# Eight of a layer's sixteen gate blocks moved from the gated-linear levels to the delta-rule chunk steps

## The diff under test

Of the sixteen gate blocks of a layer, eight stay between the levels (two to a head, so eight quarters to a head), and eight are multiplied in quarters (`gate_piece`) in the opening (eight quarters) and in each of the three pairs (eight quarters each) of the chunk steps. For a PSUM bank to put them in, the turned inverses of both chunks of a pair now share bank 2, and bank 3 goes to the gate blocks. So the turned inverse of the second chunk (`turned(n, k, 1)`) waits until ScalarE has taken that of the first, and the matmuls of steps 0 and 4, which ran interleaved for both chunks, are issued as two separate runs. ScalarE splits and copies the moved blocks out between its takes in the chunk steps, GpSimd makes their low parts there, and the reading back waits on them as before. No arithmetic is added or left out.

```diff
--- before.py
+++ after.py
@@ -30,6 +30,9 @@
 C_RW = 64
 RW_CHUNKS = T // C_RW
 C_HG = 128
+HG_GATES = 8
+PER_HEAD = HG_GATES // QT
+CHUNK_GATES = 16 - HG_GATES
 DN_ALPHA = (2 * DEPTH) ** 0.25
 RW_DECAY = math.exp(-0.5)
 RET_LOG = [math.log(1.0 - 2.0 ** (-5.0 - h)) for h in range(RET_HEADS)]
@@ -228,7 +231,9 @@
             for e in range(2):
                 jobs.add((name, l, n + e) + level, banks[e])
 
-        INVERSE, TURNED = (0, 1), (2, 3)
+        INVERSE, TURNED = (0, 1), (2, 2)
+        for g in range(CHUNK_GATES):
+            jobs.add(("gate", l, g), 3, signalled=False)
         both("sb", 0, banks=(5, 6))
         both("sl", 0, banks=(4, 7))
         both("z", 0, 0, banks=INVERSE)
@@ -437,7 +442,8 @@
 
         def use_of(b):
 
-            return b - sum(n for at, n in groups.values() if at < b) - 2 * (b >= first["ret_in", 0])
+            in_chunks = sum(min(max(b - first["gate", l] - HG_GATES, 0), CHUNK_GATES) for l in range(DEPTH))
+            return b - sum(n for at, n in groups.values() if at < b) - 2 * (b >= first["ret_in", 0]) - in_chunks
 
         def projected(eng, b, turn=0, steps=4):
 
@@ -656,7 +662,10 @@
                     sp.dma_start(v_scr.rearrange("k p t -> p k t"), V_).then_inc(S("v_out"), 16)
                 for m in range(16):
                     blocks_to(b_gate + m + 3)
-                    evacuated(sp, b_gate + m)
+                    if m < HG_GATES:
+                        evacuated(sp, b_gate + m)
+                    else:
+                        evacuated_job(sp, ("gate", l, m - HG_GATES))
                     sp.dma_start(gate_scr[l, m], ST[(b_gate + m) % 2]).then_inc(S(f"gate_out{(b_gate + m) % 2}"), 16)
                 blocks_to(b_br + 4)
                 evacuated_job(sp, ("y", l, RW_CHUNKS - 1))
@@ -723,8 +732,9 @@
             at = 0
             for l in range(DEPTH):
 
-                low_blocks(at, first["gate", l] + 16)
-                at = first["gate", l] + 16
+                in_chunks = first["gate", l] + HG_GATES
+                low_blocks(at, in_chunks + 1)
+                at = first["branch", l] + 2
 
                 def ones(at_tile, n):
                     nc.gpsimd.tensor_copy(heads(tiles(at_tile, n), 64),
@@ -744,13 +754,18 @@
 
                 end_of(0)
                 end_of(1)
+                low(in_chunks + 1)
                 pool.wait_ge(split_lo, SPLITS["hg", l] + 4)
                 ones(19, 1)
-                low_blocks(at, first["branch", l] + 2)
-                at = first["branch", l] + 2
                 for c in range(2, RW_CHUNKS):
+                    if c % 2 == 0:
+                        low(in_chunks + c)
                     job_ready(pool, ("tok", l, c - 2))
                     end_of(c)
+                    if c % 2:
+                        low(in_chunks + c)
+                low(in_chunks + CHUNK_GATES)
+                low(in_chunks + CHUNK_GATES + 1)
             low_blocks(at, blocks)
 
         LRU, LRU_OUT, RET, RET_OUT = (first[k, 0] for k in ("lru_in", "lru_out", "ret_in", "ret_out"))
@@ -996,7 +1011,7 @@
 
                 for t in range(QT):
                     if t:
-                        gate(4 * t - 1)
+                        gate(PER_HEAD * t - 1)
                     level(t, 1)
                     level(t, 2)
                     x = job_ready(act, ("v_turn", l, t))
@@ -1007,7 +1022,7 @@
                     if t == 0:
                         for k in (14, 15):
                             evacuated(act, b_hg + k)
-                    gate(4 * t)
+                    gate(PER_HEAD * t)
                     if t:
                         evacuated_job(act, ("hg_state", l, t - 1))
                     A(decay, hg[:, 4 + t, :], ACT.Exp).then_inc(S("exp_ready"), 1)
@@ -1017,15 +1032,13 @@
                     level(t, 5)
                     if t:
                         hg_root(t - 1)
-                    gate(4 * t + 1)
                     level(t, 6)
                     x = job_ready(act, ("k_turn", l, t))
                     job_read(A(wa[:, :], x, ACT.Copy), ("k_turn", l, t))
                     level(t, 7)
                     if t:
                         high_hg(t - 1)
-                    gate(4 * t + 2)
-                gate(15)
+                gate(HG_GATES - 1)
                 hg_square(3)
                 hg_root(3)
 
@@ -1060,6 +1073,13 @@
                 def values_taken(n):
                     for e in range(2):
                         take(v_tok_rw[e], ("vt", l, n + e))
+
+                def chunk_gate(g):
+
+                    b = b_gate + HG_GATES + g
+                    act.wait_ge(block_used, b + 1)
+                    act.wait_ge(S(f"gate_out{b % 2}"), 16 * (8 * l + (HG_GATES + g) // 2 + 1))
+                    job_read(A(ST[b % 2], aux[jobs(("gate", l, g))[0]][:, :], ACT.Copy), ("gate", l, g))
 
                 def opening():
                     grown(0, 0)
@@ -1069,11 +1089,15 @@
                     turned_inverse(0, 1)
                     tokens_taken(0)
                     grown(0, 2)
+                    values_taken(0)
                     turned_inverse(0, 2)
-                    values_taken(0)
+                    chunk_gate(0)
                     grown(0, 3)
+                    weights(b_gate + HG_GATES + 2)
                     turned_inverse(0, 3)
                     turned_inverse(0, 4)
+                    chunk_gate(1)
+                    weights(b_gate + HG_GATES + 3)
 
                 def pair(i):
                     n, c = 2 * i + 2, 2 * i
@@ -1087,13 +1111,17 @@
                     grown(n, 2)
                     take_y(c)
                     take(u_sb, ("u", l, c + 1))
+                    chunk_gate(2 * i + 2)
                     turned_inverse(n, 2)
+                    weights(b_gate + HG_GATES + 2 * i + 4)
                     grown(n, 3)
                     turned_inverse(n, 3)
                     take_y(c + 1)
+                    tokens_taken(n)
+                    chunk_gate(2 * i + 3)
                     turned_inverse(n, 4)
-                    tokens_taken(n)
                     values_taken(n)
+                    weights(b_gate + HG_GATES + 2 * i + 5)
 
                 def closing(c):
                     take(rhs_sb, ("rhs", l, c))
@@ -2575,7 +2603,7 @@
 
                 def piece(t, i):
 
-                    b, k = b_gate + 4 * t + i // 4, 2 * (i % 4)
+                    b, k = b_gate + PER_HEAD * t + i // 4, 2 * (i % 4)
                     ins = project(b, tiles=(k, k + 1), rows=(k, k + 1), start=(k == 0), stop=(k == 6), open_bank=(k == 0))
                     if k == 6:
                         used(ins)
@@ -2649,36 +2677,28 @@
 
                 for t in range(QT):
                     piece(t, 0)
-                    piece(t, 1)
-                    piece(t, 2)
                     turn_values(t)
                     level(t, 0)
-                    piece(t, 3)
-                    piece(t, 4)
+                    piece(t, 1)
                     level(t, 1)
                     if t:
                         hg_out(t - 1)
-                    piece(t, 5)
-                    piece(t, 6)
+                    piece(t, 2)
+                    piece(t, 3)
                     level(t, 2)
                     if t:
                         hg_square(t - 1)
-                    piece(t, 7)
-                    piece(t, 8)
+                    piece(t, 4)
                     level(t, 3)
-                    piece(t, 9)
                     level(t, 4)
                     turn_keys(t)
-                    piece(t, 10)
-                    piece(t, 11)
+                    piece(t, 5)
                     level(t, 5)
-                    piece(t, 12)
-                    piece(t, 13)
+                    piece(t, 6)
                     level(t, 6)
                     hg_state(t)
-                    piece(t, 14)
                     level(t, 7)
-                    piece(t, 15)
+                    piece(t, 7)
                 hg_out(3)
 
 
@@ -2776,14 +2796,21 @@
                     x = job_open(pe, ("xt", l, n + e, k))[:, 0:256]
                     return x, e == 1 and k in (0, 4), z_one[k][e], of(inverse_turned(n, k, e)), True, True
 
-                def turn_inverse(n, k):
-
-                    names = [("xt", l, n + e, k) for e in range(2)]
-                    if k in (0, 4):
-                        signalled(beside(turned_part(n, k, 0), turned_part(n, k, 1)), *names)
-                    else:
-                        for e in range(2):
-                            signalled(beside(turned_part(n, k, e)), names[e])
+                def turned(n, k, e):
+
+                    signalled(beside(turned_part(n, k, e)), ("xt", l, n + e, k))
+
+                gate_at = [0]
+
+                def gate_piece():
+
+                    g, k = gate_at[0] // 4, 2 * (gate_at[0] % 4)
+                    gate_at[0] += 1
+                    b, name = b_gate + HG_GATES + g, ("gate", l, g)
```

(50 more changed lines are left out.)

## What the kernel has to compute

```python
h = x * (1.0 + scale[:, None]) + shift[:, None]
proj = h @ w_in[l]
p_hg, p_rw, p_gate = jnp.split(proj, [HG_COLS, HG_COLS + RW_COLS], axis=-1)
# gated-linear branch, 4 heads of 128, chunks of 128 steps
o_hg = hgrn2_chunked(q, k_hg, i_val, log_f)            # S_t = diag(f_t) S_{t-1} + k_t v_t^T ; o_t = S_t^T q_t
y_hg = (rms(o_hg) * hg_norm_g[l] * silu(z_hg)) @ w_branch_hg[l]
# delta-rule branch, 8 heads of 64, chunks of 64 steps
# S_t = S_{t-1}(diag(w_t) - kk_t^T (a_t*kk_t)) + v_t^T k_t ; y_t = S_t r_t
y_rw = (group_norm(rwkv7_scan(r, decay, k, v, kk, a)) + bonus) * silu(z_rw) @ w_branch_rw[l]
# gates: 2 x 1024 columns of p_gate, that is sixteen blocks of 128 columns
g_hg, g_rw = jnp.split(p_gate, N_BRANCH, axis=-1)
merged = jax.nn.sigmoid(g_hg) * y_hg + jax.nn.sigmoid(g_rw) * y_rw
x = layer_norm(DN_ALPHA * x + (1.0 + gate_raw[:, None]) * (merged @ w_out[l]), ln_g[l], ln_b[l])
```

## The kernel as it stood

| | |
|---|---|
| median of 3 executions | 1882.11 us (1881.96 to 1889.62) |
| span of the profiled execution, first to last instruction | 1887.7 us |
| TensorE busy | 93% (weight loads 74%) |
| VectorE busy | 59% |
| ScalarE busy | 43% |
| GpSimd busy | 37% |
| chain that ended last: TensorE / issue / VectorE | 65% / 16% / 11% |
| costliest line of that chain | TensorE, projections into `proj`, 40% |

### One profiled run, no edit

How to read it: one execution, slowest core, us unless ns; L and a number is a source line. 1 busy time by engine, 2 the same in 40 slices (tenths; PEclk the granted TensorE clock), 3 DMA queues, 4 the chain that set the end, 5 groups by cost and what they waited for, 6 DMA issues and landing times.

```text
span 1887.7 us, 35833 instructions
## 1 busy us (share of the span) xinstructions
PE 1751.5 (93%) x14760; PEld 1388.1 (74%) x14760; DVE 1105.4 (59%) x1451; ACT 820.4 (43%) x1225; POOL 703.5 (37%) x488
## 2 busy tenths in 40 slices
PE   8999999977998999999977997899997999999996
PEld 7777777766776877777766784766676888888875
DVE  5666687744368118887743465557835445646454
ACT  3433655532534443645532634356825323323332
POOL 2554443310153435633210251443443534344342
PEclk9999999999999999999999998999999999999998
DMA  9772222200431522232200432421243322122232
GB/s 359 264 245 78 89 95 84 91 26 5 168 100 57 174 78 78 90 96 94 81 27 5 168 102 88 156 67 57 78 138 130 92 65 89 59 87 67 69 99 101
DMA packets 63203, 193.26 MB, mean 102 GB/s; under 512 B 5936, under 2 KB 6192, under 8 KB 62672
## 3 DMA queue, kind: packets, MB, share of 16 engines
q1 hardware_dynamic: 63056, 191.10, 30.7%
HBM read 173.25 MB, written 17.83 MB: 101 GB/s over the span
## 4 chain that ended last, share of the span: by engine, by line
PE 65%; issue 16%; DVE 11%; ACT 4%; POOL 4%; POOLq 0%; DVEq 0%; ACTq 0%
PE proj L2426 40%; PE aux L2445 7%; POOL w_lo_sb L710 4%; PE aux L2693 4%; DVE slots_sb L1422 2%; DVE area_sb L1422 2%; DVE slots_sb L1425 1%; PE aux L2606 1%; PE proj L2693 1%; PE aux L3153 1%; PE aux L3159 1%; PE aux L2456 1%; PE aux L2467 1%; PE aux L3150 1%; DVE slots_sb L2116 1%
## 5 line engine op out<-in xcount | busy, mean ns | idle before, releaser
L710 POOL TENSOR_TENSOR w_lo_sb<-w_raw_sb,w_hi_sb 128x512 fp32r<-128x512 f32 x462 | 686.0, 1506 | 1009.9 <-ACT w_hi_sb L797 1009.8
L2426 PE MATMUL proj<-act_hi_sb,w_hi_sb 128*128 128x512 f32 x1480 | 601.1, 406 | 14.8 <-DVE slots_sb L1425 2.9
L2426 PE MATMUL proj<-act_hi_sb,w_lo_sb 128*128 128x512 f32 x1480 | 578.3, 391 | 0.0
L2426 PE MATMUL proj<-act_lo_sb,w_hi_sb 128*128 128x512 f32 x1480 | 576.9, 390 | 0.0
L797 ACT ACTIVATE w_hi_sb<-w_raw_sb 128x1024 fp32r<-128x1024 f32 x231 | 244.3, 1058 | 661.3 <-PE proj L2426 484.6
L2426 PEld LDWEIGHTS proj<-act_hi_sb,w_hi_sb 128*128 128x128 f32 x1480 | 278.3, 188 | 98.4 <-issue 30.1
L2426 PEld LDWEIGHTS proj<-act_lo_sb,w_hi_sb 128*128 128x128 f32 x1480 | 278.6, 188 | 61.6 <-issue 7.7
L2426 PEld LDWEIGHTS proj<-act_hi_sb,w_lo_sb 128*128 128x128 f32 x1480 | 278.1, 188 | 59.9
L2445 PE MATMUL aux<-act_hi_sb,w_hi_sb 128*128 128x512 f32 x336 | 138.1, 411 | 23.9 <-issue 18.2
L1422 DVE TENSOR_TENSOR area_sb<-area_sb 128x256 f32<-128x256 f32 (+1 forms) x180 | 117.6, 697 | 44.7 <-PE aux L2607 28.5
L2693 PE MATMUL aux<-area_sb 64*64 64x64 f32 x4096 | 111.3, 222 | 32.6 <-issue 20.1
(11 more groups left out here) (316 smaller groups left out, 2303.1 us busy)
## 6 DMA issues: line engine op xcount, KB each, us to landing
w_raw_sb<-wall SPq DMA_DIRECT2D x231, 512.0 KB, 3.6
area_sb<-w_ada SPq DMA_DIRECT2D x32, 512.0 KB, 5.5
slots_sb<-w_ada SPq DMA_DIRECT2D x32, 256.0 KB, 7.1
gate_scr<-stage_sb SPq DMA_DIRECT2D x32, 256.0 KB, 2.1
area_sb<-gate_scr SPq DMA_DIRECT2D x8, 1024.0 KB, 9.2
x_scr<-area_sb SPq DMA_DIRECT2D x3, 2048.0 KB, 7.9
area_sb<-x_scr SPq DMA_DIRECT2D x2, 2048.0 KB, 13.6
area_sb<-lru_gates SPq DMA_DIRECT2D x1, 3584.0 KB, 13.3
```

Source lines behind the costliest of these rows:

```text
L710: nc.gpsimd.tensor_tensor(w_lo[:, b % 2, :, :].rearrange("p k n -> p (k n)")[:, half], w_raw[:, b % 2, half], w_hi[:, b % 2, :, :].rearran ...
L2426: ins = MM(bank, w[:, s, k, :], a[:, t, :], start=(start and i == 0), stop=(stop and i == len(terms) - 1))
```

## Expected

TensorE was taken to bound the levels, with VectorE becoming the bound after the change. Levels -36 us and chunk steps +45 us summed to +9, so 1891 us, range 1870 to 1911; slower by over 0.5% had 0.42.

## Timing with the edit

Run time went up by 1.4%.

The changed kernel takes 1911.13 us (median, 1910.14 to 1914.83) where the kernel before, with one more execution beside the three above, takes 1883.57: a ratio of 1.0141, 95% interval 1.0123 to 1.016, so some 27 us slower.

A forecast was written before the change was run, and what follows sets the result against it.

The forecast's parts named there:

- TensorE bounds the levels, and half of its gate work leaves: Levels: TensorE is busy for all 32.54 us of a head and loses 11.1 us of work, leaving 21.4.
- The levels give 18 us a layer, because VectorE becomes the bound with about 3 us of idle a head: Levels: a head takes some 28 us, 4.5 less, as VectorE bounds it; 18 us less a layer, 36 in both.
- VectorE's work stays at 24.76 us a head: Levels: VectorE's busy time of 24.76 us a head is taken as unchanged, so at most 7.8 us a head can go.
- strongest way to the other side: Both stages: VectorE almost without idle time in the levels (-56 us), quarters filling every chunk-step gap (+42), giving 1868 us.
- The chunk steps grow by 22 to 23 us a layer: Chunk steps: 44.5 us of quarters against 24.5 us of idle time, plus turned inverses; 45 us in both layers.
- perhaps 2 a layer: Chunk steps: turned inverses, run apart and through one bank, cost perhaps 2 us a layer.
- The clock stays at full speed in both stages: Levels and chunk steps: TensorE's clock is granted in full in both and should stay so.
- The sum: Both stages: -36 us from levels and +45 from chunk steps give +9, so 1891 us; idle time moves into the levels.

## Review

### Why the forecast had the direction and missed the size

The main cause of the loss: the chunk steps grew by 54.2 us, and the levels, which could have given all of it back, gave back only 25.1, because ScalarE's queue held the exponentials of level 4 behind a gate block that TensorE had not finished. With nothing but that place in the queue changed the kernel took 1880.77 us in place of 1911.13, and the levels of the two layers 97.1 and 97.3 us in place of 111.6 and 114.4. The same change of place in the kernel before left it at 1881.66 us against 1884.1, so the place costs only once half of the gate blocks are gone. With that order put right the move is a draw: the levels -56.7 us, the chunk steps +54.2, and 0.998 of the time before.

Point by point:

- **TensorE bounds the levels, and half of its gate work leaves.** Right. A quarter (six of the 24 matmuls of a gate block) takes 1.39 us there, eight blocks of four quarters 44.5 us a layer; TensorE was busy all of the levels before and for 91.69 of 111.60 us after.
- **The levels give 18 us a layer, because VectorE becomes the bound with about 3 us of idle a head.** This step failed. They gave 13.9 and 11.2 us, 25.1 in place of 36. VectorE did not become the bound: it idled 26.5 of 111.6 us in layer 0, over 6 us a head. The estimate looked at VectorE's waits on TensorE, the ones that a shorter TensorE queue removes, took the exponentials only as something that stays as it is, and did not look at the order of ScalarE's queue. There the split and copy of a head's first gate block stand ahead of the exponentials of level 4. Before the change ScalarE reached that split when the block was already used (it started at 310.31 us without a wait); now VectorE is ready earlier, ScalarE is let go only at 307.55 us, when TensorE has finished the block, and 3.42 us of VectorE's time a head go. The Trainium skill ("Perfetto Trace Analysis", Tensor Engine Instruction) says that "ACT/DVE/GPSIMD are strict FIFO"; the trace agrees, the exponentials started at 309.99 us, though the last of the VectorE operations that make their input ended at 305.28 (303.93 + 1.35), 4.7 us earlier.
- **VectorE's work stays at 24.76 us a head.** This missed, to the good side. It fell too, from 95.97 to 85.12 us, together with GpSimd's beside it (45.06 to 27.13 us), whose low parts of the moved blocks are made in the chunk steps now. That allowed more than the 18 us: with the place in ScalarE's queue put right the levels gave 28.4 and 28.3 us a layer, 56.7 in both, which the forecast had (as 56) only for its strongest way to the other side.
- **The chunk steps grow by 22 to 23 us a layer.** Right in kind, low in size: +26.4 and +27.8, 54.2 us in place of 45. The term that was mis-sized is the quarters' own time. It was taken at the pace of the levels, 1.39 us each and 44.5 a layer. Between the small matmuls each of the 32 quarters of either layer took 1.58 to 1.60 us from its first start to the start of the next matmul (386.81 to 388.41 in the rows below), together 50.8 us a layer, 6.3 more. That is about the whole rise of TensorE's busy time (50.1 us in layer 0, 51.6 in layer 1). Against it 23.7 of the 30.8 us of idle time were filled. With 21 of the 24 matmuls of each moved block left out the stage fell from 142.4 to 120.3 us, so TensorE's own work sets its length; the changed bank and order alone lengthened the stage by 5.2 us in both layers together, where the forecast had perhaps 2 a layer, and the kernel by about 7.
- **The clock stays at full speed in both stages.** In the changed chunk steps the granted clock was full (1.00). Before the change it was not quite full in layer 0's: the rows that were read end at 470 us, and from 474 to 480 us it was 0.50. In the levels it fell to 0.92 and 0.91, after gaps such as the one of 2.17 us, with matmul starts 0.42 us apart (1.2 GHz) in place of 0.23 (2.4 GHz). The Trainium skill ("TensorE: Matmul & The Clock Gate", What's actually happening) describes a clock gate that passes half of the pulses when the engine has been idle; the trace agrees with the two levels. The order of ScalarE's queue alone brought it back to 0.98, so it was a consequence and not the first cause.
- **The sum.** -36 + 45 = +9 and 1891 us were forecast; -25.1 + 54.2 = +29.1 and 1911.13 us came, at the very upper edge of the range given (1870 to 1911), so the direction was forecast and the size was not. Both terms were off in the same direction, 11 and 9 us. The thought behind the sum holds: idle time was not filled but moved, 23.7 us out of the chunk steps and 19.9 us into the levels of layer 0.

A quarter in the chunk steps of the changed kernel, between small matmuls:

```profile
386.20 0.68 PE L2713 MATMUL aux<-area_sb 64*64 64x64 f32 x16
386.81 0.50 PE L2454 MATMUL aux<-act_hi_sb,w_hi_sb 128*128 128x512 f32 x1
387.15 0.39 PE L2454 MATMUL aux<-act_lo_sb,w_hi_sb 128*128 128x512 f32 x1
387.38 0.40 PE L2454 MATMUL aux<-act_hi_sb,w_lo_sb 128*128 128x512 f32 x1
387.62 0.39 PE L2454 MATMUL aux<-act_hi_sb,w_hi_sb 128*128 128x512 f32 x1
387.85 0.40 PE L2454 MATMUL aux<-act_lo_sb,w_hi_sb 128*128 128x512 f32 x1
388.08 0.40 PE L2454 MATMUL aux<-act_hi_sb,w_lo_sb 128*128 128x512 f32 x1
388.41 0.80 PE L2713 MATMUL aux<-area_sb 64*64 64x64 f32 x20
```

Open: how much of the slower levels the lower clock would cost without ScalarE's wait, since the two went together; and why, with the new bank and order alone, the chunk steps of one layer grew by 7.9 us and those of the other shrank by 2.7, of which a shift of the lower clock from one layer to the other is only a part.

### What to carry to other kernels

The orders of all the queues in a stage were set to the pace of the engine that was full. When filler work leaves that stage, walk each in-order queue for an operation that waits for the filler and stands ahead of something critical. Such a place can cost nothing today (changing it in the kernel before moved the time by less than it varies) and 30 us once the full engine is no longer full.

Work moved into another stage's gaps is paid there by its excess over the gaps that it really fills. Here 50.8 us of quarters a layer met 30.8 us of idle time, of which 7.1 stayed open. Take the time of the moved work from how it will run in its new place: cut into single quarters between small matmuls it took 1.59 us a quarter and not 1.39.

### What the runs showed of the hardware

VectorE's operations with two inputs in SBUF last longer while GpSimd computes. The same multiplication of two 128x512 tiles, in the kernel before, with GpSimd at work beside it:

```profile
298.08 1.44 DVE L1422 TENSOR_TENSOR area_sb<-area_sb,spare_sb 128x512 f32<-128x512 f32 x1
...
297.69 2.98 POOL L710 TENSOR_TENSOR w_lo_sb<-w_raw_sb,w_hi_sb 128x512 fp32r<-128x512 f32 x2 [3.53 <-ACT w_hi_sb L797]
```

and in the changed kernel, where GpSimd's work ended at 311.2 us and began again at 326.2:

```profile
322.55 0.68 DVE L1450 TENSOR_TENSOR area_sb<-area_sb,spare_sb 128x512 f32<-128x512 f32 x1
...
308.69 2.49 POOL L719 TENSOR_TENSOR w_lo_sb<-w_raw_sb,w_hi_sb 128x512 fp32r<-128x512 f32 x2 [6.84 <-ACT w_hi_sb L812]
...
326.21 2.99 POOL L719 TENSOR_TENSOR w_lo_sb<-w_raw_sb,w_hi_sb 128x512 fp32r<-128x512 f32 x2 [15.03 <-ACT w_hi_sb L812]
```

1.44 against 0.68 us; the four operations of this kind in layer 0's levels took 1.56 us on average before and 0.92 after. The four of the same size with one input in PSUM took 0.68 us in both kernels. GpSimd pays as well: its two subtractions take 2.98 and 2.99 us where they overlap VectorE's operations, and 2.49 at 308.69 us, where VectorE idles for most of that time. The Trainium skill ("SBUF — State Buffer", Who interferes with whom) says that a VectorE instruction with two SBUF inputs contends with a GpSimd instruction that reads SBUF; the trace agrees. It fits the fall of VectorE's busy time in the levels by 10.9 us, though none of its work was moved; no run here took GpSimd's work away by itself.
